# Expert outputs summed by one product per 64 tokens in column tiles, and the first ranked expert's weights asked for one wait sooner

## The chip, the cores and the metric

The kernel runs on one core of one Trainium2 chip. The metric is the device time of one execution in microseconds (us). A core has five engines that work at the same time: TensorE (PE in the profile, its weight loads PEld) multiplies, VectorE (DVE) and ScalarE (ACT) work on elements, GpSimd (POOL) does small steps and the indirect transfers, and SyncE (SP) issues most of the DMA transfers. All of them share 16 DMA engines. All data is float32.

## The reference

Two layers of a decoder trunk, for 1024 prompt tokens and 8 sample tokens that are carried together as 1032 rows of 1024 values. Each layer is a mixer (projection, windowed attention and a gated convolution, output projection), a layer norm, a mixture of experts, and a layer norm again. What the change touches is the end of each layer:

```
def layer_norm(x, g, b):
    mu = xf.mean(-1); var = square(xf - mu).mean(-1)
    return (xf - mu) * rsqrt(var + 1e-5) * g + b
...
gate = p(group) * renormalised p(expert | group)        # top-2 of 32 experts for each token
y = zeros((t, d)).at[flat_tok[order]].add(y_sorted)     # two expert outputs per token, added
x = layer_norm(alpha*x + y)
```

So each of the 1032 tokens has two expert outputs, and the layer's output row is the layer norm of their sum and the residual.

## The kernel before

Tokens are held in nine tiles: eight of 128 rows (`NB` = 8) and a ninth of 8 rows (`NS` = 8). A layer runs in four stages: the input projection, attention and output projection with the first layer norm, 32 experts (gate and up product, hidden, down product), and the closing stage.

**The experts.** Each expert gathers its tokens' rows from the table `ytok` in HBM by an indirect transfer that POOL issues, and scatters its outputs back into it. `ytok` has two copies of each token's row, `k` = 0 and `k` = 1, one for each of the token's two experts; the copy for `k` = 0 already carries the residual. Experts 0 and 1 are the static ones: they are known ahead, and their weights are loaded early. From expert 2 on the experts are ranked by load, and their numbers are read from the table `order`. SP asks for the weights. Ahead of the first ranked expert it waits for `order_ready` and for `xg_in0` and `xg_in1`, which say that the gathered rows of experts 0 and 1 have landed (L476 to L478). The weights of an expert are gate and up (2048 KB each) and down (2048 KB).

**The closing stage.** When all scatters have landed, SP loads the rows back: `first_in(t)` (L516) brings the `k` = 0 rows of tile t into `xin[t]`, `second_in(t)` (L520) the `k` = 1 rows into `second[t]`, each a transfer of 512 KB over 128 partitions. PE adds the two by `outputs_summed` (L556): for each half of 512 columns, a product with the identity for `xin[t]` (L567) and one for `second[t]` (L569), into the same bank of PSUM. From the sum the layer norm is made: statistics (`statistics2`, DVE L1869 and L1872; in the last layer ACT's L1286, L1292 and L1298 for all tiles but the first), 1/sqrt on POOL (L2058, L2063, L2065), a first pass on DVE (`shifted2`, L1881) and a second (`scaled2`, L1887). SP stores the tile (L536). Each engine takes its work strictly in the order in which it is written.

In the layer before the last, only tiles 0 to 4 (`SUMMED` = 5) are added on PE. Tiles 5 to 8 are loaded by `first_in`, and POOL then issues a transfer for each that adds the second rows on the way (`second_added`, L2071). SP issues the loads of tiles 5 to 8 in between the others. There PE has two pairs of banks for the sums, and turns each finished tile for the next layer's projection (`x_turned`, L583): sum 0, sum 1, sum 2, turn 0, sum 3, turn 1, sum 4, turn 2, then the first projection (L595), whose input ACT copies out of PSUM (L1100). In the last layer PE does the nine sums in a row over four pairs of banks.

## Time and profile before

| what | us |
|---|---|
| median of 3 runs | 2174.56 (2174.32 to 2181.47) |
| the profiled execution | 2183.16 |
| its span, first to last instruction | 2181.3 |
| last layer: first load of the closing stage issued, end of the span | 2129.18, 2181.3 |
| layer before: first load issued, first projection of the next layer starts | 1055.99, 1085.27 |
| PE busy | 2072.5 (95% of the span) |

Times in the rows are counted from the span's start. The profiled execution took 8.6 us more than the median, so differences worked out in it are added to the median. A row of the chain of waits says what the end of the program was waiting for at that moment. "PEclk" is the granted clock of TensorE: 1.00 is 2.4 GHz, 0.50 is 1.2 GHz.

### The profile page before, as it was taken

Reading aid. Unit: us, or ns where it says so; the run is one execution under the profiler, and the core shown is the slowest. Engines: PE = TensorE matmul, PEld = TensorE weight load, DVE = VectorE, ACT = ScalarE, POOL = GpSimd, SP = SyncE. Lnnn points to the kernel's source line nnn. Section 1 sums busy time; section 2 is a strip of 40 time slices with the busy share of each in tenths; the row PEclk is TensorE's granted clock in tenths of the full one; section 3 lists DMA queues with packets and bytes.
Section 4 is the critical chain, followed back from the end, with each engine's and each line's share of the span. In section 5 each row is a group of like instructions: output and inputs, shape, how many; then the busy total and the mean of one; then the engine's idle time right before and its main releaser. Section 6 shows DMA issues by size and latency. Waiting matters only on the chain.

```text
span 2181.3 us, 32300 instructions
## 1 busy us (share of the span) xinstructions
PE 2072.5 (95%) x13024; PEld 1221.7 (56%) x13024; DVE 805.1 (37%) x1547; ACT 325.7 (15%) x856; POOL 222.1 (10%) x250
## 2 busy tenths in 40 slices
PE   8999999989999999899799999999999999999986
PEld 5666655565555655455366666555645556554542
DVE  4512166672222222222482123766622221222224
ACT  2011123311111011111010111333001110110103
POOL 1200000000111111110231000000001100111101
PEclk9999999999999999999899999999999999999997
DMA  6601131348999999998634101413689999999956
GB/s 223 193 30 38 41 128 68 113 158 316 360 392 400 414 384 396 392 387 334 231 123 120 39 29 32 158 59 116 228 325 391 399 406 395 392 388 394 379 219 236
DMA packets 77465, 535.92 MB, mean 246 GB/s; under 512 B 14586, under 2 KB 23674, under 8 KB 52386
## 3 DMA queue, kind: packets, MB, share of 16 engines
q1 hardware_dynamic: 64050, 498.37, 59.5%
q0 software_dynamic: 13264, 35.44, 4.8%
q8 instruction: 107, 1.75, 0.3%
q14 instruction: 44, 0.36, 0.0%
HBM read 494.14 MB, written 54.08 MB: 251 GB/s over the span
## 4 chain that ended last, share of the span: by engine, by line
PE 91%; DVE 4%; issue 3%; DMA 1%; ACT 1%; POOL 1%; DVEq 0%; SPq 0%; POOLq 0%
PE ps L925 20%; PE ps L616 19%; PE ps L969 10%; PE ps L763 9%; PE ps L905 6%; PE ps L595 4%; PE ps L893 3%; PE ps L976 3%; PE ps L921 3%; PE ps L949 2%; PE ps L567 1%; PE ps L963 1%; PE ps L569 1%; PE ps L805 1%; PE ps L705 1%
## 5 line engine op out<-in xcount | busy, mean ns | idle before, releaser
L927 PE MATMUL ps<-arena 128*64 128x256 f32 x1920 | 450.9, 391 | 0.0
L925 PE MATMUL ps<-arena 128*64 128x256 f32 x1920 | 450.9, 391 | 0.0
L616 PE MATMUL ps<-arena 128*128 128x344 f32 x1440 | 421.2, 453 | 0.0
L925 PEld LDWEIGHTS ps<-arena 128*64 128x64 f32 x1920 | 255.0, 135 | 175.9 <-issue 23.9
L616 PEld LDWEIGHTS ps<-arena 128*128 128x128 f32 x1440 | 272.0, 190 | 142.9 <-issue 3.6
L969 PE MATMUL ps<-arena 128*64 128x512 f32 x480 | 236.5, 639 | 22.3 <-issue 19.9
L927 PEld LDWEIGHTS ps<-arena 128*64 128x64 f32 x1920 | 254.5, 135 | 0.0
L971 PE MATMUL ps<-arena 128*64 128x512 f32 x480 | 236.8, 640 | 0.0
L763 PE MATMUL ps<-arena 128*128 128x512 f32 x448 | 195.9, 594 | 2.7 <-issue 2.7
L1703 DVE SCALAR_TENSOR_TENSOR arena<-ps,gates,arena 64x256 f32<-64x256 f32 (+1 forms) x128 | 60.9, 476 | 354.9 <-ACT arena L1228 354.9
L1970 POOL DMA_INDIRECT ytok<-arena,gidx x64 | 60.3, 942 | 955.3 <-DVE arena L1731 924.2
L763 PEld LDWEIGHTS ps<-arena 128*128 128x128 f32 x448 | 84.0, 190 | 105.1 <-issue 105.1
L969 PEld LDWEIGHTS ps<-arena 128*64 128x64 f32 x480 | 65.1, 145 | 137.0 <-issue 133.8
L1228 ACT ACTIVATE arena<-ps 64x256 f32<-64x256 f32 (+1 forms) x128 | 48.9, 382 | 618.9 <-PE ps L927 535.7
L905 PE MATMUL ps<-arena 128*32 128x256 f32 x2048 | 129.4, 405 | 10.7 <-DVE arena L1724 9.2
L905 PEld LDWEIGHTS ps<-arena 128*32 128x32 f32 x2048 | 68.2, 112 | 77.4 <-issue 36.2
L1093 ACT COPY arena<-ps 128x344 f32<-128x344 f32 x90 | 40.1, 446 | 361.1 <-PE ps L616 324.1
L1944 POOL TENSOR_SCALAR rstd<-mv 128x1 f32<-128x1 f32 (+1 forms) x18 | 21.6, 1203 | 693.8 <-DVE mv L1353 693.8
L595 PE MATMUL ps<-arena 128*128 128x344 f32 x288 | 86.0, 454 | 5.6 <-ACT arena L1100 5.6
L1362 DVE SCALAR_TENSOR_TENSOR arena<-arena,sinT 32x344 f32<-32x344 f32 x120 | 76.6, 638 | 26.2 <-ACT arena L1093 16.5
L1119 ACT ACTIVATE arena<-arena,sm 128x256 f32<-128x256 f32 x128 | 63.7, 499 | 90.5 <-DVEq L1438 90.5
L595 PEld LDWEIGHTS ps<-arena 128*128 128x128 f32 x288 | 53.6, 190 | 32.3 <-issue 6.5
(262 smaller groups left out, 2133.0 us busy)
## 6 DMA issues: line engine op xcount, KB each, us to landing
arena<-in_w_gate SPq DMA_DIRECT2D x64, 2048.0 KB, 24.0
arena<-in_w_up SPq DMA_DIRECT2D x64, 2048.0 KB
arena<-in_w_down SPq DMA_DIRECT2D x64, 2048.0 KB
arena<-in_w_in SPq DMA_DIRECT2D x36, 512.0 KB, 3.5
ytok<-arena SPq DMA_DIRECT2D x32, 512.0 KB, 3.5
arena<-ytok SPq DMA_DIRECT2D x29, 512.0 KB, 9.3
arena<-out_y_all SPq DMA_DIRECT2D x16, 512.0 KB, 3.5
out_y_all<-arena SPq DMA_DIRECT2D x16, 512.0 KB
```

Of the source, the lines that this page charges most:

```text
L595: last = mm(ps[:, bank, 0:CH], wring[:, c, k * P:(k + 1) * P], xT[:, k, ch * CH:(ch + 1) * CH], start=(k == 0), stop=(k == KD - 1))
L616: last = mm(ps[:, 3 * half + ch, 0:CH], wring[:, slot, k * P:(k + 1) * P], xT[:, k, ch * CH:(ch + 1) * CH], start=(k == 0), stop=(k == KD ...
L763: last = mm(ps[0:rows, 6 + n, :], mix[k], wo[:, k, n * 512:(n + 1) * 512], start=(k == 0), stop=(k == KD - 1))
L893: last = tr(ps[:, k // 4, (k % 4) * P:(k % 4) * P + rows], xg_by_row[slot + 2 * (turn % 2)][0:rows, k], ident[0:rows, 0:rows])
L905: last = mm(ps[QUART * t:QUART * (t + 1), 5, 0:256], xgT[:, slot, k, HALF:MID], w[slot3][q][:, k], start=(k == 0), stop=(k == KD - 1))
L921: last = mm(ps[:, 2 + q, at_c:at_c + 256], xgT[:, slot, k], w[slot3][q][:, k], start=(k == 0), stop=(k == KD - 1))
L925: mm(ps[HALF:P, 2 + q, 0:256], xgT[:, slot, k, 0:HALF], wg_half[slot3][q][:, k], start=(k == 0), stop=(k == KD - 1))
L927: last = mm(ps[0:HALF, 2 + q, 0:256], xgT[:, slot, k, 0:HALF], wu_half[slot3][q][:, k], start=(k == 0), stop=(k == KD - 1))
L969: mm(ps[0:HALF, 6, :], hT[:, f, 0:HALF], wd[slot][:, f, 0:512], start=(f == 0), stop=(f == FD - 1))
L971: last = mm(ps[HALF:P, 7, :], hT[:, f, 0:HALF], wd[slot][:, f, 512:DM], start=(f == 0), stop=(f == FD - 1))
L976: last = mm(ps[QUART * t:QUART * (t + 1), 5, 0:256], hT[:, f, HALF:MID], wd[slot][:, f, t * 256:(t + 1) * 256], start=(f == 0), stop=(f == ...
L1362: last = v.scalar_tensor_tensor(rot[to, i % 2], ztmp[of, r % 3, cols], 2.0 * (q % 2) - 1, sinT[of, cols], ALU.mult, ALU.mult)
```

## The change

The two copies of a token are now added inside one product. A load no longer brings 128 rows of one copy but 64 rows: `both_in(t)` fills the lower 64 partitions of a tile with 64 tokens of copy 0 and the upper 64 with the same tokens of copy 1, `xin[t]` for the first 64 tokens of the tile and `second[t]` for the next. The stationary operand `both` is two identities of 64 on top of each other, so a product over 128 rows gives 64 sums. Two such products, for the two sets of 64 tokens, go to the lower and the upper 64 partitions of one bank. The ninth tile is loaded as 8 and 8 rows into `both_s` and takes a product with `both8`. `both` and `both8` are made once, at the start, by two DVE instructions.

Besides, SP waits only for `xg_in0` ahead of the first ranked expert's weights, and in the layer before the last DVE does the second pass of tile 0 ahead of the statistics of tile 1. The layout of the addresses and the counts of the semaphores follow.

```
 def rows_in(l, t):
-    return 16 + (32 if t < SUMMED else 16) * l
+    return 16 + (64 if t < SUMMED else 16) * l
...
-                for slot in range(2):
-                    sp.wait_ge(s[f"xg_in{slot}"], 16 * (NE // 2 * l + 1))
-                    settle(sp, s["sp_passed"])
+                sp.wait_ge(s["xg_in0"], 16 * (NE // 2 * l + 1))
+                settle(sp, s["sp_passed"])
                 gate_up_in(2, 2, ranked_expert(2))
...
-                def second_in(t):
-                    sp.dma_start(second[t][0:tile_rows(t)], rows_of[T + t * P:T + t * P + tile_rows(t), :]
-                                 ).then_inc(s[f"l2_in{t}"], 16)
+                def both_in(t):
+                    if t == NB:
+                        for k in range(2):
+                            sp.dma_start(both_s[k * NS:(k + 1) * NS], a["ytok"][k, SEQ:T, :]
+                                         ).then_inc(s[f"l2_in{t}"], 16)
+                        return
+                    for tile, r0 in ((xin[t], t * P), (second[t], t * P + HALF)):
+                        for k in range(2):
+                            sp.dma_start(tile[k * HALF:(k + 1) * HALF], a["ytok"][k, r0:r0 + HALF, :]
+                                         ).then_inc(s[f"l2_in{t}"], 16)
...
                 for h in range(2):
-                    cols = slice(h * 512, (h + 1) * 512)
-                    mm(ps[0:rows, 2 * (t % ring) + h, :], ident[0:rows, 0:rows], xin[t][0:rows, cols],
-                       start=True, stop=False)
-                    last = mm(ps[0:rows, 2 * (t % ring) + h, :], ident[0:rows, 0:rows], second[t][0:rows, cols],
-                              start=False, stop=True)
+                    bank, cols = 2 * (t % ring) + h, slice(h * 512, (h + 1) * 512)
+                    if t == NB:
+                        last = mm(ps[0:NS, bank, :], both8[:], both_s[:, cols], start=True, stop=True)
+                    else:
+                        mm(ps[0:HALF, bank, :], both[:], xin[t][:, cols], start=True, stop=True)
+                        last = mm(ps[HALF:P, bank, :], both[:], second[t][:, cols], start=True, stop=True)
...
+            step.mark(v.tensor_tensor(both[:], ident[:, 0:HALF], ident[:, HALF:P], ALU.add))
+            step.mark(v.tensor_tensor(both8[:], ident[0:2 * NS, 0:NS], ident[0:2 * NS, NS:2 * NS], ALU.add))
...
                     for p in range(1, NT):
                         shifted2(p - 1, rows_at[p - 1], p - 1)
+                        if p == 1:
+                            scaled2(0, rows_at[0], 0)
                         statistics2(p, rows_at[p], p)
-                        scaled2(p - 1, rows_at[p - 1], p - 1)
+                        if p > 1:
+                            scaled2(p - 1, rows_at[p - 1], p - 1)
```

SP, the loads of the layer before the last, with the wait for the scatters ahead of the first. Before (L516 is `first_in`, L520 `second_in`):

```order
L516 DMA arena<-ytok 128x1024 [waits ov_out,sc_out0,sc_out1]
L520 DMA arena<-ytok 128x1024
L516 DMA arena<-ytok 128x1024
L520 DMA arena<-ytok 128x1024
L516 DMA arena<-ytok 128x1024 x2
L520 DMA arena<-ytok 128x1024
```

And now (L528 is `both_in`, L517 `first_in`):

```order
L528 DMA arena<-ytok 64x1024 [waits ov_out,sc_out0,sc_out1]
L528 DMA arena<-ytok 64x1024 x7
L517 DMA arena<-ytok 128x1024
L528 DMA arena<-ytok 64x1024 x4
L517 DMA arena<-ytok 128x1024
```

Two loads over 128 partitions for a tile became four over 64, the lower and the upper half of the partitions in turn; the loads of tiles 5 to 8 keep their form and their places between the tiles. In the last layer 16 loads of 128 rows and 2 of 8 became 32 of 64 rows and 2 of 8.

DVE at the same place. Before (L1869 and L1872 are the statistics, L1881 the first pass, L1887 the second):

```order
L1881 SCALAR_TENSOR_TENSOR arena<-ps,mv,lnp 128x1024 [waits l2_stat]
L1869 BN_STATS stat<-ps 128x6 [waits l2_stat,l2_mm]
L1869 BN_STATS stat<-ps 128x6
L1872 BN_AGGR mv<-stat 128x2 [waits dve_step]
L1887 SCALAR_TENSOR_TENSOR arena<-arena,rstd,lnp 128x1024 [waits l2_rstd,l2_used]
```

And now (L1877 and L1880 are the statistics, L1889 the first pass, L1895 the second):

```order
L1889 SCALAR_TENSOR_TENSOR arena<-ps,mv,lnp 128x1024 [waits l2_stat]
L1895 SCALAR_TENSOR_TENSOR arena<-arena,rstd,lnp 128x1024 [waits l2_rstd,l2_used]
L1877 BN_STATS stat<-ps 128x6 [waits l2_stat,l2_mm]
L1877 BN_STATS stat<-ps 128x6
L1880 BN_AGGR mv<-stat 128x2 [waits dve_step]
```

Tile 0's second pass, with its wait for POOL's 1/sqrt, stands ahead of tile 1's statistics; from tile 1 on the order is the old one.

## Rows read from the trace of the kernel before

**Rows 1.** The page, busy time: us, share of the span, instructions.

```profile
PE 2072.5 (95%) x13024; PEld 1221.7 (56%) x13024; DVE 805.1 (37%) x1547; ACT 325.7 (15%) x856; POOL 222.1 (10%) x250
```

**Rows 2.** The chain of waits, last layer's closing stage: start us, us, what.

```profile
2129.57 4.43 DMA arena<-ytok
...
2136.18 1.71 PE ps L569 x2
...
2139.18 0.86 PE ps L569 x2
```

**Rows 3.** Timeline of SP in that stage: start us, us, engine, line, operation.

```profile
2129.18 0.34 SPq L516 DMA_DIRECT2D arena<-ytok  x1
...
2138.98 0.35 SPq L520 DMA_DIRECT2D arena<-ytok  x1
```

**Rows 4.** Timeline of ACT and DVE in that stage, near its end.

```profile
2164.11 1.02 ACT L1286 ACTIVATE arena<-ps 128x1024 f32<-128x1024 f32 x1 [1.13 <-PE ps L569]
...
2166.22 0.20 ACT L1292 ACTIVATE sums<-sums 128x1 f32<-128x1 f32 x1
2167.64 1.01 ACT L1286 ACTIVATE arena<-ps 8x1024 f32<-8x1024 f32 x1 [1.22 <-PE ps L569]
...
2164.12 1.28 DVE L1887 SCALAR_TENSOR_TENSOR arena<-arena,rstd,lnp 128x1024 f32<-128x1024 f32 x1
```

**Rows 5.** A stretch of 2 us there: busy, at the end clock, DMA share, GB/s.

```profile
2144.00:2146.00 2.00, 2.00 (x6) 0.87 (x5) 0.00 (x0) 0.84 (x3) 0.00 (x0) 1.00 1.03 412
```

**Rows 6.** Stretches of 1 us while the two half loads of `wo` move.

```profile
78.00:79.00 1.00, 1.00 (x5) 0.69 (x4) 0.99 (x2) 0.00 (x0) 0.23 (x1) 1.00 1.00 197
...
80.00:81.00 1.00, 1.00 (x5) 0.67 (x4) 0.20 (x1) 0.00 (x0) 0.00 (x0) 1.00 1.12 246
...
87.00:88.00 1.00, 1.00 (x5) 0.70 (x4) 0.99 (x2) 0.00 (x0) 0.49 (x1) 1.00 1.01 406
```

**Rows 7.** DMA issues from 64 to 86 us: times, KB each, median us to landing.

```profile
arena<-in_w_o SPq DMA_DIRECT2D x2, 1024.0 KB, 15.1
```

**Rows 8.** The chain of waits, closing stage of the layer before.

```profile
1056.37 4.57 DMA arena<-ytok
...
1083.20 0.89 PE ps L583 x8
1084.11 1.02 ACT arena L1100
1085.27 4.87 PE ps L595 x16
```

**Rows 9.** Timeline there: POOL's first adding transfer, and DVE's second pass of tile 0.

```profile
1070.52 1.02 POOL L2071 DMA_DIRECT2D arena<-ytok  x1
...
1072.65 1.27 DVE L1887 SCALAR_TENSOR_TENSOR arena<-arena,rstd,lnp 128x1024 f32<-128x1024 f32 x1
```

**Rows 10.** A stretch of 2 us there, with stores and adding transfers.

```profile
1074.00:1076.00 2.00, 2.00 (x12) 1.40 (x11) 2.00 (x3) 0.61 (x1) 1.49 (x2) 1.00 1.04 213
```

**Rows 11.** Timeline of PE: products of 64 columns in pairs, full clock.

```profile
2122.08 0.59 PE L969 MATMUL ps<-arena 128*64 128x512 f32 x1
2122.09 0.59 PE L971 MATMUL ps<-arena 128*64 128x512 f32 x1
2122.51 0.59 PE L969 MATMUL ps<-arena 128*64 128x512 f32 x1
```

**Rows 12.** Stretches of 2 us around a thinly used PE, last expert.

```profile
2116.00:2118.00 2.00, 0.42 (x2) 0.31 (x2) 1.94 (x4) 0.00 (x0) 0.00 (x0) 1.00 0.00 0
2118.00:2120.00 2.00, 1.73 (x4) 0.59 (x6) 0.42 (x2) 0.00 (x0) 0.91 (x1) 0.54 0.00 0
```

**Rows 13.** Around the first ranked expert's weights: SP, PE, and a stretch of 2 us.

```profile
495.67 0.37 SPq L441 DMA_DIRECT2D arena<-in_w_gate  x1
...
508.05 1.13 PE L893 MATMUL ps<-ident,arena 96*128 96x96 f32 x8
...
528.00:530.00 2.00, 2.00 (x20) 1.04 (x16) 0.00 (x0) 0.00 (x0) 0.00 (x0) 1.00 0.00 0
```

More of the change, by code:

```diff
@@ L122, in build @@
         ones = sb("ones", [P, P])
+        both = sb("both", [P, HALF])
+        both8 = sb("both8", [2 * NS, NS])
         upper = sb("upper", [P, P])
@@ L267, in build @@
         xin = [at(29552 + 1024 * t, DM) for t in range(NB)] + [at(27496, DM, parts=NS)]
-        second = [at(14448 + 1024 * t, DM) for t in range(4)] + [at(o, DM) for o in (37744, 38768, 39792, 28528)] \
-            + [at(26464, DM, parts=NS)]
+        second = [at(14448 + 1024 * t, DM) for t in range(4)] + [at(o, DM) for o in (37744, 38768, 39792, 28528)]
+        both_s = at(27496, DM, parts=2 * NS)
         FIRST3 = [(c, ch) for ch in range(NCH) for c in range(3)]
@@ L517, in first_in @@
                                  ).then_inc(s[f"l2_in{t}"], 16)
-                def second_in(t):
-                    sp.dma_start(second[t][0:tile_rows(t)], rows_of[T + t * P:T + t * P + tile_rows(t), :]
-                                 ).then_inc(s[f"l2_in{t}"], 16)
+                def both_in(t):
[8 more added lines that the diff above has]
+                                         ).then_inc(s[f"l2_in{t}"], 16)
                 if l < DEPTH - 1:
                     for t in range(SUMMED):
-                        first_in(t)
-                        second_in(t)
+                        both_in(t)
                         if 0 < t < SUMMED:
@@ L530, in _ @@
                     for t in range(NT):
-                        first_in(t)
-                        second_in(t)
+                        both_in(t)
                 for t in range(NT):
@@ L557, in outputs_summed @@
             def outputs_summed(l, t):
-                rows = P if t < NB else NS
                 ring = 4 if l == DEPTH - 1 else 2
-                pe.wait_ge(s[f"l2_in{t}"], BASE + rows_in(l, t) + 32)
+                pe.wait_ge(s[f"l2_in{t}"], BASE + rows_in(l, t) + (64 if t < NB else 32))
                 if t >= ring:
```

## The prediction

> **What bounds the kernel now.** I read the page's busy times first: PE is busy 95% of the span [rows 1], so only the stretches in which PE waits or does work that can go are worth anything. The chain of waits says where they lie. One is the closing stage of each layer, where the chain holds the landing of the first loads and then PE's sums one after another. I read it stage by stage.
>
> In the last layer SP issues the 18 loads from 2129.18 to 2139.3 [rows 3], the first tile has landed at 2134.0 (2129.57 plus 4.43), and PE does nine sums. A sum is four products of 512 columns, each a row of two records: 1.71 us at the low clock, 0.86 at the full one [rows 2], so 3.43 us for a tile at the full clock. The loads run faster than that: a tile is 2 times 512 KB, 1.05 MB, and at the 412 GB/s of the stage [rows 5] it takes 2.55 us. ACT needs from 2164.11 to 2166.42, 2.3 us, for a tile [rows 4], DVE two passes of 1.28. So **PE bounds the last stage now**, at 3.43 us a tile: ACT starts on tile 7 at 2164.11 and on the ninth at 2167.64 [rows 4]. What follows, 13.7 us to the end of the span, is a tail that the change leaves alone.
>
> In the layer before, the first tile has landed at 1060.94, PE makes five sums with three turned tiles in between, and the first projection starts at 1085.27, after the third turned tile and ACT's copy [rows 8]. From there to the next layer's attention PE is busy nearly all the time, so the start of the projection is the number that counts, and a shift of it shifts all that follows.
>
> **The change, part by part.**
>
> The products. Two products of 64 columns that go to different halves of the partitions run at the same time: the rows of L969 and L971 start 0.01 us apart, and the next pair 0.43 us later [rows 11]. So a pair over 512 columns with its two records takes 0.86 us, and a sum takes 2 times 0.86, 1.72 us at the full clock and 3.4 at the low one, where it took 3.43 and 6.8. PE gives up half of its work in both stages, 1.7 us a tile.
>
> The loads. This is where the change asks for something in return, and it decides the forecast. Each load now reaches 64 partitions. The trace has two such transfers in a row, also with 4 KB runs: the half loads of `wo`, 1024 KB each, the first to the lower and the second to the upper 64 partitions [rows 7]. From 77 to 84 us they move 197 to 209 GB/s in six slices of seven, with all DMA engines shown as busy, while the 128-partition part behind them moves 406 [rows 6]. Only in the slice where the first gives way to the second is it 246 [rows 6]. A transfer over half of the partitions thus runs at half of the rate, and two for different halves overlap where one follows the other. The new loads are 256 KB each, a fourth of these, with the halves in turn, so such a change-over comes every 1.0 to 1.3 us, no longer than the slice in which it showed. Low bound 200 GB/s (nothing gained at a change-over), high bound 412 (the two halves in step, no loss). I take 250, the rate of the change-over, as the row that is most like the new stream. A tile then takes 4.2 us (5.2 at 200).
>
> The Trainium skill states the same under "SBUF — State Buffer", section "Door 1: The DMA port swizzle (why `[64,N]` ≈ `[32,N]`)": 64 partitions reach half of the ports, with an asymptote near 218 GB/s; the rows of `wo` agree. The section "Can I just issue two DMAs to hit both halves?" grants two concurrent half transfers 6% over one; by that rule the stream would run near 210 GB/s, and the time would come near that of the first rival below.
>
> Issuing is no bound: 18 loads were issued in 10.15 us, 0.56 each [rows 3], so the four of a tile take 2.3 us, less than the 4.2 of their data. The stores stand behind all loads in SP's order and delay none of them.
>
> **Last layer at 250 GB/s.** The first tile lands 1.6 us later than before (4.2 less 2.55), at 2135.6, and the eighth seven tiles later, at 2165.0. PE now waits for loads: 1.7 us of work in 4.2. Around 2116 a PE that was busy 0.42 us of 2 was at the low clock in the next slice [rows 12], so I count a sum between 1.72 and 3.4, at 2.6. The eighth sum ends at 2167.6, the ninth can be taken up 2.6 later (ACT's 2.3 would allow little less), at 2170.2, against 2167.64 now: **+2.6 us**. At 200 GB/s the eighth lands at 2136.7 plus 36.7, 2173.4, the result is +11. At 412 it lands at 2151.9, the sum takes 1.72 and ACT 2.3, and the ninth follows at 2155.9: -11.7.
>
> **Layer before at 250 GB/s.** The first tile lands at 1060.9 plus 1.6, 1062.5. Up to the fifth there are four more tiles, 16.8 us, three whole loads of 512 KB (tiles 5 to 7) at 1.28 us each, 3.8, and POOL's adding transfers. Two or three of these are issued by then; the first was issued at 1070.52 [rows 9]. With stores and adding transfers in flight the rate drops to 213 GB/s [rows 10], so one costs up to 2.2 us; I take 3.5 in all, between 0 (they fill idle ports) and 6.6. The fifth tile lands at 1086.6. Then comes the sum at 2.6, the turned tile and ACT's copy with its wait, 1.2 each (0.89 and 1.16 now [rows 8]): the projection starts at 1091.6, 6.3 us later than now. Its first products start after a thinly used PE, some at the low clock: +1, up to 2. Together **+7.3 us**. At 200 GB/s the fifth lands at 1091.7 and the result is +12.4. At 412 the loads don't bind; the five sums take some 8 us less than now, but the waits for DVE's passes between them take half of it back: -4.
>
> The second pass of tile 0, 1.27 us at 1072.65 [rows 9], moved ahead of tile 1's statistics, lets PE turn tile 0 some 1.5 us sooner. That is on the path only where the loads are not; with the fifth tile's landing last, it is worth 0, and it costs 0 for the same reason. If loads keep up, it is worth up to 1.5, which is in the -4.
>
> The weights. SP asked for the first ranked expert's weights at 495.67 [rows 13], when the second static expert's rows had landed. POOL issues the two gathers about 1.5 us apart, so the request comes 1 to 2 us sooner in each layer. Nothing waits for it: the DMA queues run empty at 528 [rows 13], before that expert is reached, and no PE wait on these weights is in the trace. Worth 0, bound -2 a layer. In return 4 MB start beside the second gather; its rows are first used at 508.05 [rows 13], more than 10 us on, so that cover holds and is worth 0; without it, the cost would be the gather's own delay, 1 or 2 us. The two instructions for `both` and `both8` stand in VectorE's start-up and hide behind the first projections: 0.
>
> Sum: 2.6 + 7.3 + 0 = +9.9 us on a span of 2181.3. On the median of 2174.56 that is 2184.
>
> **The rivals.**
>
> Half transfers serialize fully (slower). This is one mechanism, in the closing loads of both layers: the DMA engines that share a port stay in step, so a change-over every microsecond gains nothing and the stream moves at 200 to 220 GB/s. It decides from the point where a tile's loads take longer than the 3.43 us that its sum took, 306 GB/s. For it: the six slices at 197 to 209. Against it: the 246 of the seventh. Price: 11 and 12.4, so 2198 at 200, 2191 at 215.
>
> Half transfers overlap well (faster). Where the lower half's transfer is still running on some DMA engines, others are already on the upper half, and each has a port for itself. Loads then take 2.55 to 3 us, PE's 1.72 is hidden, and the stage is paced by the loads, ACT's 2.3 and DVE's 2.56. For it: the loads are small, and the halves alternate. Against it: no row shows a half transfer above 250. Price: -11.7 and -4, so 2159 at 412; at 350 GB/s some 2165.
>
> Between them, near 300 to 330 GB/s, PE's gain and the loads' loss cancel: 2167 to 2176.
>
> The change doesn't do what it says. The order shows that it does: four 64-row loads a tile, one wait less on SP. What could fail is that the gathered rows land so close together that the weights come no sooner; the time would not show it.
>
> **How the numbers follow.** Forecast, 225 to 290 GB/s, 2177 to 2191: 0.45, with 2184 in its middle. Serialized, 2191 to 2198: 0.25. In between, 2166 to 2176: 0.14. Overlapping well, 2158 to 2165: 0.16. A measurement of this kernel tells 0.5%, 10.9 us, from no change, so faster means below 2163.7 and slower above 2185.4. Faster: most of the last case, 0.15. Slower: the serialized case and somewhat less than half of the forecast's, 0.44. Within: 0.41. For 8 in 10 the range runs from 2162 to 2195, which takes in most of both rivals.
>
> **What would show it.** The stretches of the closing loads should read about 250 GB/s with a DMA share near 1; 200 or 400 there names the rival. PE should wait for `ytok` before nearly every sum in the last layer, tiles coming 4.2 us apart, with the clock going up and down. The projection should start near 6 us later after the first load's issue than the 29.3 us it takes now. In the experts nothing should move but the time of the first ranked request. I am wrong if the rate at the change-overs is not what governs small alternating transfers, or if the low clock costs more than 1 us a sum.

## The result, and the profile after

The changed kernel is **slower**: 2198.3 us median (2189.15 to 2204.53, 14 runs) against 2180.07 us for the kernel before (2174.32 to 2189.01, 14 runs). The ratio is 1.0078, 95% interval [1.0063, 1.0094], some 17 us. The prediction said 2184 with a range up to 2195, so the time lies above the range. Part of that is the base: 2174.56 was the median of three runs, and over 14 runs it is 2180.07, on which the forecast of +9.9 us would be 2190 and the upper end of its range 2200.5. The other part is in the sum: +9.9 forecast, about +17 measured.

The profiled execution took 2202.65 us, its span 2200.8. The page of the changed kernel, busy times, then the costliest form of the new product and the new loads (columns as in the page's parts 5 and 6: line, engine, operation, shape, count, then busy us and mean ns, then the idle time just before them and what ended it; for the loads KB and median us to landing):

```profile
PE 2062.9 (94%) x13020; PEld 1211.5 (55%) x13020; DVE 804.9 (37%) x1549; ACT 324.5 (15%) x856; POOL 221.6 (10%) x250
...
L575 PE MATMUL ps<-arena,both 128*64 128x512 f32 x52 | 38.3, 879 | 48.1 <-DMA arena<-ytok 48.1
...
arena<-ytok SPq DMA_DIRECT2D x52, 256.0 KB, 10.6
```

PE is busy 9.6 us less than in [rows 1], and waits 48.1 us for `ytok` ahead of its sums. The work went, and a wait larger than it came.

The last layer's closing stage, timeline of SP (start us, us, engine, line, operation, count):

```profile
2141.63 20.65 SPq L528 DMA_DIRECT2D arena<-ytok  x32
2162.32 0.85 SPq L523 DMA_DIRECT2D arena<-ytok  x2
```

Stretches of 2 us there (busy us and count of PE, its weight loads, DVE, ACT, POOL, then the granted clock, the DMA share and GB/s):

```profile
2144.00:2146.00 2.00, 0.00 (x0) 0.00 (x0) 0.00 (x0) 0.00 (x0) 0.00 (x0) 0.50 1.02 234
2150.00:2152.00 2.00, 1.93 (x6) 0.26 (x2) 0.04 (x1) 0.00 (x0) 0.00 (x0) 0.65 1.03 229
2152.00:2154.00 2.00, 0.72 (x4) 0.40 (x6) 1.82 (x4) 0.00 (x0) 0.18 (x1) 1.00 1.04 229
```

And the timeline of PE, where the brackets hold the idle time before an instruction and what ended it:

```profile
2148.66 1.09 PE L575 MATMUL ps<-arena,both 128*64 128x512 f32 x1 [12.65 <-DMA arena<-ytok]
2153.28 0.61 PE L575 MATMUL ps<-arena,both 128*64 128x512 f32 x1 [1.36 <-DMA arena<-ytok]
2158.19 1.07 PE L575 MATMUL ps<-arena,both 128*64 128x512 f32 x1 [2.97 <-DMA arena<-ytok]
...
2180.98 0.61 PE L575 MATMUL ps<-arena,both 128*64 128x512 f32 x1 [2.52 <-DMA arena<-ytok]
...
2183.52 3.58 PE L573 MATMUL ps<-arena,both 16*8 16x512 f32 x4
```

All 16 DMA engines are busy (share 1.02 to 1.04). In the stretches of 2 us from 2144 to 2180 they move 223 to 234 GB/s, 229 in the mean, where they moved 412 before [rows 5]. The sums start 4.6 us apart ((2180.98 - 2148.66) / 7), each after a wait for its load. From the first load's issue to the end of the span the stage takes 59.2 us, 52.1 before: **+7.05 us**.

The layer before, timeline of PE, the second to the fifth sum and the first projection (L601):

```profile
1071.30 1.09 PE L575 MATMUL ps<-arena,both 128*64 128x512 f32 x1 [0.83 <-DMA arena<-ytok]
1077.44 1.09 PE L575 MATMUL ps<-arena,both 128*64 128x512 f32 x1 [2.46 <-DMA arena<-ytok]
1085.38 0.61 PE L575 MATMUL ps<-arena,both 128*64 128x512 f32 x1 [2.35 <-DMA arena<-ytok]
1093.51 1.09 PE L575 MATMUL ps<-arena,both 128*64 128x512 f32 x1 [3.54 <-DMA arena<-ytok]
1099.21 4.86 PE L601 MATMUL ps<-arena 128*128 128x344 f32 x16 [1.19 <-ACT arena L1106]
```

The first load there was issued at 1059.51, so the projection starts 39.7 us after it, where it took 29.3 [rows 3, 8 and the table of before]: **+10.4 us**. The two stages together give +17.5 us, which on 2180 is 0.80%: the whole of the measured ratio. What lies outside them has not moved beyond what differs between executions: the first load of the layer before is issued between 1048.7 and 1059.5 in the profiles of all kernels here, though what runs ahead of it differs in nothing but the weights' wait and two short DVE instructions at the start.

The weights, timeline of POOL and SP in the first layer after:

```profile
491.30 1.25 POOL L1968 DMA_INDIRECT arena<-ytok,gidx  x1 [20.46 <-issue]
```

```profile
496.48 0.36 SPq L443 DMA_DIRECT2D arena<-in_w_gate  x1
```

The request comes 5.2 us after the first gather, where it came 7.0 after it (495.67 in [rows 13], the gather at 488.63).

### The profile page after: what moved, and what is told of

Same layout as the page of the kernel before. It is cut to its first block, busy times and chain, and to the rows that moved or that the text cites. A ratio compares the mean times of both kernels' runs of the same rounds, so it can differ in the third digit from the quotient of the medians.

```text
span 2200.8 us, 32318 instructions
## 1 busy us (share of the span) xinstructions
PE 2062.9 (94%) x13020; PEld 1211.5 (55%) x13020; DVE 804.9 (37%) x1549; ACT 324.5 (15%) x856; POOL 221.6 (10%) x250
## 4 chain that ended last, share of the span: by engine, by line
PE 88%; DVE 4%; issue 3%; DMA 2%; SPq 1%; ACT 1%; POOL 1%; DVEq 0%; POOLq 0%
PE ps L931 20%; PE ps L622 19%; PE ps L975 10%; PE ps L769 9%; PE ps L911 6%; PE ps L601 4%; PE ps L899 3%; PE ps L982 3%; PE ps L927 3%; DMA arena<-ytok 2%; PE ps L955 2%; SPq L528 1%; PE ps L969 1%; PE ps L811 1%; PE ps L711 1%
## 5 line engine op out<-in xcount | busy, mean ns | idle before, releaser
L622 PEld LDWEIGHTS ps<-arena 128*128 128x128 f32 x1440 | 272.2, 190 | 142.7 <-issue 3.6
L769 PEld LDWEIGHTS ps<-arena 128*128 128x128 f32 x448 | 84.0, 190 | 105.0 <-issue 105.0
L601 PE MATMUL ps<-arena 128*128 128x344 f32 x288 | 86.0, 454 | 5.6 <-ACT arena L1106 5.6
L575 PE MATMUL ps<-arena,both 128*64 128x512 f32 x52 | 38.3, 879 | 48.1 <-DMA arena<-ytok 48.1
```

The costliest lines, as they stand in the source:

```text
L601: last = mm(ps[:, bank, 0:CH], wring[:, c, k * P:(k + 1) * P], xT[:, k, ch * CH:(ch + 1) * CH], start=(k == 0), stop=(k == KD - 1))
L622: last = mm(ps[:, 3 * half + ch, 0:CH], wring[:, slot, k * P:(k + 1) * P], xT[:, k, ch * CH:(ch + 1) * CH], start=(k == 0), stop=(k == KD ...
L769: last = mm(ps[0:rows, 6 + n, :], mix[k], wo[:, k, n * 512:(n + 1) * 512], start=(k == 0), stop=(k == KD - 1))
```

## The experiments

**The theory:** a transfer that reaches only the lower or the upper 64 partitions runs at half of the rate, and this paces both closing stages. **Its rivals:** the other two edits; the products' new form, with gaps and a low clock; the number and size of the transfers. Two lengths were read from each profile, beside the ratio: P, from the first load's issue in the layer before to the first projection, and Q, from the last layer's first load to the end of the span. "Sum" is the change of P and Q against the kernel before, and in brackets what share of 2180 us it is. P and Q come from one profiled execution each. The closing stages of e2 are those of the kernel before, so its 28.9 and 53.7 show how much they differ between executions: 0.4 and 1.6 us.

| kernel | P | Q | sum | ratio, 95% |
|---|---|---|---|---|
| before | 29.3 | 52.1 | | |
| changed | 39.7 | 59.2 | +17.5 (0.80%) | 1.0078 [1.0063, 1.0094] |
| e1 sums alone | 38.9 | 59.2 | +16.8 (0.77%) | 1.0086 [1.0065, 1.0107] |
| e2 weights alone | 28.9 | 53.7 | +1.2 (0.05%) | 1.0001 [0.9986, 1.0016] |
| e3 split by rows | 43.5 | 60.4 | +22.5 (1.03%) | 1.0103 [1.0083, 1.0124] |
| e4 copy by copy | 123.8 | 183.2 | +225.6 (10.3%) | 1.1054 [1.1028, 1.1080] |
| e5 paired rows | 32.5 | 43.0 | -5.9 (-0.27%) | 0.9981 [0.9969, 0.9992] |
| e6 even and odd | 32.2 | 43.4 | -5.8 (-0.26%) | 0.9988 [0.9976, 1.0000] |
| e7 split by columns | 29.2 | 52.6 | +0.4 (0.02%) | 1.0021 [1.0008, 1.0035] |
| e8 one product | 32.0 | 43.6 | -5.8 (-0.27%) | 0.9966 [0.9951, 0.9981] |
| e9 last layer only | 28.7 | 43.0 | -9.7 (-0.44%) | 0.9965 [0.9949, 0.9980] |
| e10 loads later | 29.6 | 42.0 | -9.7 (-0.45%) | 0.9966 [0.9949, 0.9983] |
| e11 adds later | 25.4 | 42.1 | -13.9 (-0.64%) | 0.9950 [0.9929, 0.9970] |
| e12 halves grouped | 40.2 | 59.5 | +18.2 (0.84%) | 1.0121 [1.0087, 1.0154] |

**e1, the sums alone.** The changed kernel with two edits undone:

```
-                sp.wait_ge(s["xg_in0"], 16 * (NE // 2 * l + 1))
-                settle(sp, s["sp_passed"])
+                for slot in range(2):
+                    sp.wait_ge(s[f"xg_in{slot}"], 16 * (NE // 2 * l + 1))
+                    settle(sp, s["sp_passed"])
...
-                        if p == 1:
-                            scaled2(0, rows_at[0], 0)
                         statistics2(p, rows_at[p], p)
-                        if p > 1:
-                            scaled2(p - 1, rows_at[p - 1], p - 1)
+                        scaled2(p - 1, rows_at[p - 1], p - 1)
```

> The changed kernel with its other two edits undone: the request for the first ranked expert's weights waits for both static experts' rows again, and the second pass of tile 0 follows tile 1's statistics again. Theory (the 64-partition loads bound both closing stages, at about 229 GB/s): nothing of the loss lies in these two edits, so the ratio to the kernel before stays at 1.0078, between 1.006 and 1.009, and the first projection starts 39 to 40 us after the first load's issue. Rival A (a good part of the 19.5 us lies in the early weights, which crowd the second gather and leave layer 0 some 3.5 us late): 1.003 to 1.006. Rival B (the moved second pass holds DVE back in the layer before): the projection starts 2 us or more sooner than in the changed kernel.

1.0086, and P is 38.9: the whole loss is there without the two edits. Rivals A and B fall.

**e2, the weights alone.** The kernel before with the first three lines of that diff the other way round.

> The kernel before with only the weights' wait changed (the first ranked expert's weights are asked for when the first static expert's rows have landed). Theory: no wait depends on it, ratio 1.000, within 0.001. Rival A: the 4 MB crowd the second gather or push later weights, and the stage up to the closing loads of the first layer grows by some 3.5 us, in two layers 2 to 7 us: 1.001 to 1.003.

1.0001: the edit is worth nothing, as predicted. With e1 on the other side, this is shown from both.

**e3, the loads alone.** The products stay, each load is cut into two of 64 partitions (`second_in` likewise):

```
-                    sp.dma_start(xin[t][0:tile_rows(t)], rows_of[t * P:t * P + tile_rows(t), :]
-                                 ).then_inc(s[f"l2_in{t}"], 16)
+                        for r in (0, HALF):
+                            sp.dma_start(xin[t][r:r + HALF], rows_of[t * P + r:t * P + r + HALF, :]
+                                         ).then_inc(s[f"l2_in{t}"], 16)
```

> The kernel before, its four products a tile and its waits kept, but in both closing stages each load of 128 tokens is issued as two transfers of 64 partitions (256 KB each), lower and upper half in turn; tiles 5 to 7 in the layer before stay whole. So the loads are those of the changed kernel without PE's halved work. Theory (half transfers run at about 229 GB/s wherever they stand, a tile in 4.6 us): the last layer's sums come every 4.6 us, its ninth tile reaches ACT 7 to 10 us later than in the kernel before, the first projection of the layer before starts 10 to 13 us later after the first load's issue, ratio 1.008 to 1.011: equal to the changed kernel's or a little worse, since a sum is longer. Rival C (the new form of the products costs the time: pairs on half the columns of the array with gaps and a low clock): the loads alone do nothing, ratio 0.999 to 1.002, rate near 400 GB/s.

Stretches of e3 in the last layer:

```profile
2150.00:2152.00 2.00, 2.00 (x5) 0.87 (x4) 0.38 (x1) 0.00 (x0) 0.00 (x0) 0.82 1.05 229
2152.00:2154.00 2.00, 2.00 (x7) 0.80 (x6) 1.82 (x4) 0.00 (x0) 0.35 (x2) 1.00 1.04 231
```

229 and 231 GB/s again (215 to 236 from 2142 to 2176), with the old products and PE busy all the time in these stretches. The loads alone cost 22.5 us; the changed kernel's 17.5 are these less 5.0 that PE's halved work gives back. Rival C falls.

**e4, one transfer for both copies.** To get 128 partitions per transfer with the new layout:

```
-                        for k in range(2):
-                            sp.dma_start(tile[k * HALF:(k + 1) * HALF], a["ytok"][k, r0:r0 + HALF, :]
-                                         ).then_inc(s[f"l2_in{t}"], 16)
+                        sp.dma_start(tile[:], a["ytok"][:, r0:r0 + HALF, :]
+                                     ).then_inc(s[f"l2_in{t}"], 16)
```

> The changed kernel, but each operand of a product (64 tokens, both copies, 128 rows) comes in one transfer over all 128 partitions, 512 KB, as large as the loads of the kernel before; products and all else as changed. Theory: the loads run near 400 GB/s again, a tile in 2.6 us; in the last layer the ninth tile reaches ACT some 10 us sooner than in the kernel before (first tile 4.8 us after the issue, eight tiles more at 2.6 to 2.9, a sum of 2.6), the layer before gains about 4: ratio 0.992 to 0.995, faster than both kernels. Rival C (the products' form costs): it stays above 1.002 although the loads are fast. Rival D (the two-part source, copy and token, makes a transfer slow whatever its destination): rate 200 to 250 GB/s, ratio near 1.008.

1.1054: none of the cases came near. A stretch of 10 us in e4's last layer, then SP's first issues in the layer before:

```profile
2280.00:2290.00 10.00, 0.00 (x0) 0.00 (x0) 0.00 (x0) 0.00 (x0) 0.00 (x0) 0.50 0.13 52
```

```profile
1057.27 19.67 SPq L527 DMA_DIRECT2D arena<-ytok  x4
1076.98 9.81 SPq L517 DMA_DIRECT2D arena<-ytok  x1
...
1098.59 12.67 SPq L517 DMA_DIRECT2D arena<-ytok  x1
```

A DMA share of 0.13 is two engines of 16, and the rate is an eighth of 412. The source is walked as 2 copies of 64 rows. Issuing alone holds SP for 4.9 us each at first (19.67 / 4), where those of e5 take 0.6 to 0.7. The ordinary loads of tiles 5 and 6 (L517), issued behind such transfers, hold it for 9.8 and 12.7. The next run asks whether the 2 is the cause.

**e5, paired rows.** One transfer again, walked token by token, so that the two copies of a token lie in neighbouring partitions:

```
+                        sp.dma_start(tile[:], a["ytok"][:, r0:r0 + HALF, :].rearrange("k t d -> t k d")
...
-            step.mark(v.tensor_tensor(both[:], ident[:, 0:HALF], ident[:, HALF:P], ALU.add))
+            step.mark(v.tensor_tensor(both[:], ident[:, 0:P:2], ident[:, 1:P:2], ALU.add))
```

> The changed kernel, but each operand (64 tokens, both copies) comes in one transfer of 512 KB whose rows alternate: partition 2i holds copy 0 of token i, partition 2i+1 copy 1, and the matrix of ones and zeros is laid out to match. The source is walked token by token (64 steps of 2 rows), where the transfer of the run before walked copy by copy (2 steps of 64 rows). Theory (in that run the two outermost steps went to 2 DMA engines of 16: DMA share 0.13, 52 GB/s; 64 steps reach all of them, and all partitions are written): rate 380 to 415 GB/s, a tile in 2.6 us; from the last layer's first load issue to the end 41 to 46 us instead of 52.1, the first projection 23 to 27 us after the first load instead of 29.3; ratio 0.992 to 0.996, faster than both kernels. Rival C (the products' form or the low clock costs the time): 0.999 or more in spite of the fast loads. Rival D (any two-part source is slow): rate under 250 GB/s, 1.005 or more.

A stretch of e5 in the last layer:

```profile
2150.00:2152.00 2.00, 1.38 (x8) 0.40 (x6) 1.92 (x3) 1.74 (x6) 0.74 (x2) 1.00 1.04 414
```

414 GB/s with the same bytes and the same two-part source: the order of its steps was what held e4 to two engines. The Trainium skill says how, in "DMA: Bandwidth & Descriptors", section "Why a DMA increments its semaphore by 16 and not by 1": the number of engines is the largest up to 16 that divides the slowest dimension of both access patterns, which is 2 for e4 and 16 here. The trace agrees, with a share of 0.13 and 1.04.

Q is 43.0, inside its 41 to 46. But P is 32.5 where 23 to 27 was expected, and the ratio 0.9981 is above the 0.992 to 0.996. The fifth sum in the layer before waits for its load:

```profile
1081.91 1.08 PE L574 MATMUL ps<-arena,both 128*64 128x512 f32 x1 [5.53 <-DMA arena<-ytok]
```

The last layer gains 9.2 us, the layer before **loses** 3.2 at full rate. That is a new question, taken up in e8 to e11.

**e6, even and odd partitions.** Four transfers of 256 KB as in the changed kernel, with another destination (`both` is laid out as in e5):

```
-                            sp.dma_start(tile[k * HALF:(k + 1) * HALF], a["ytok"][k, r0:r0 + HALF, :]
+                            sp.dma_start(tile[k:P:2], a["ytok"][k, r0:r0 + HALF, :]
```

> The changed kernel with its four transfers of 256 KB and 64 rows a tile, one copy each, but each goes to every second partition (even ones, odd ones) instead of the lower or upper half. Number, size and source of the transfers are the changed kernel's. Theory (what halves the rate is that a transfer reaches only one half of the partitions): rate 380 to 415 GB/s, ratio 0.993 to 0.997; SP's issue of four transfers in 2.6 us now ties with the data, so a little slower than with one transfer an operand. Rival E (the size or number of transfers halves the rate, or 64 partitions do wherever they lie): 220 to 240 GB/s as in the changed kernel, ratio 1.007 to 1.009.

```profile
2151.00:2153.00 2.00, 1.38 (x9) 0.57 (x8) 2.00 (x2) 1.91 (x3) 0.67 (x2) 1.00 1.00 402
```

That is e6's last layer, 402 GB/s (393 to 406 once the stream is under way), and Q is 43.4 instead of 59.2. Only the partitions, and the matrix to match, differ from the changed kernel. Number, size, source and 64 rows a transfer are no cause; **which** 64 is. Rival E falls. By the ratio it missed for the same reason as e5.

**e7, split by columns.** The kernel before, each load cut in two halves of the columns:

```
+                        for c in (0, 512):
+                            sp.dma_start(xin[t][:, c:c + 512], rows_of[t * P:t * P + P, c:c + 512]
+                                         ).then_inc(s[f"l2_in{t}"], 16)
```

> The kernel before, its products and waits kept, with each load of 128 tokens issued as two transfers of 256 KB over all 128 partitions, one for each half of the columns (runs of 2 KB instead of 4 KB); tiles 5 to 7 in the layer before stay whole. As many transfers and bytes as the run with its loads split by rows, which was 1.0103. Theory: 370 GB/s or more, PE stays the bound, ratio 0.999 to 1.002. Rival E (number or size of the transfers): 1.006 or more.

```profile
2136.00:2138.00 2.00, 2.00 (x6) 0.86 (x5) 1.82 (x4) 0.00 (x0) 0.20 (x1) 1.00 1.06 404
```

That is the highest of e7's stretches; from 2134 to 2148 they read 384 to 404 GB/s, where the kernel before has 410 to 424. The rate is some 5% lower, still well over what PE's 3.43 us a tile asks for, and P and Q are as before. The ratio of 1.0021 is a little over the 0.999 to 1.002 expected. P and Q don't explain it, though they come from an execution of 2179.03 us, 4.8 under e7's median, so it stays open. It is far from e3's 1.0103, and rival E falls here too.

**e8, PE's gain alone.** The loads of before, the second copy is not added:

```
-                    mm(ps[0:rows, 2 * (t % ring) + h, :], ident[0:rows, 0:rows], xin[t][0:rows, cols],
-                       start=True, stop=False)
-                    last = mm(ps[0:rows, 2 * (t % ring) + h, :], ident[0:rows, 0:rows], second[t][0:rows, cols],
-                              start=False, stop=True)
+                    last = mm(ps[0:rows, 2 * (t % ring) + h, :], ident[0:rows, 0:rows], xin[t][0:rows, cols],
+                              start=True, stop=True)
```

> The kernel before with its loads, but of each sum only the first copy is taken (two products a tile instead of four, the second copy is not added): PE's work is halved as in the changed kernel, with full-rate loads. It prices PE's gain alone. Theory: the loads (2.6 us a tile) and ACT (2.3) take over from PE's 3.43: from the last layer's first load issue to the end 42 to 45 us instead of 52.1, the first projection 3 to 6 us sooner, ratio 0.992 to 0.995. Rival F (PE's gain is worth little, since the clock falls in its gaps and ACT and DVE stand close behind): 0.997 to 1.000.

The same pattern as e5 with the old loads: Q falls by 8.6 us, P rises by 2.8, and the ratio is 0.9966, between theory and rival F. So the loss in the layer before comes with a faster PE, whatever the loads' form. e8's PE there (third, fourth and fifth sum, with the turns of tiles 0 and 1, L581):

```profile
1066.95 1.96 PE L567 MATMUL ps<-arena,ident 128*128 128x512 f32 x4 [1.18 <-DMA arena<-ytok]
1069.54 1.09 PE L581 MATMUL ps<-ident,arena 128*128 128x128 f32 x8 [0.63 <-DVE arena L1885]
1070.79 1.95 PE L567 MATMUL ps<-arena,ident 128*128 128x512 f32 x4 [0.16 <-DVE arena L1879]
1073.46 1.09 PE L581 MATMUL ps<-ident,arena 128*128 128x128 f32 x8 [0.72 <-DVE arena L1885]
1081.21 3.70 PE L567 MATMUL ps<-arena,ident 128*128 128x512 f32 x4 [6.66 <-DMA arena<-ytok]
```

The kernel before, start of the fifth sum:

```profile
1079.60 1.02 PE L567 MATMUL ps<-arena,ident 128*128 128x512 f32 x2
```

Before, the fifth sum started 23.6 us after the first load (1055.99) without a wait. Here it starts after 26.3 (first load at 1054.94), having waited 6.66 us for its load, and runs at the low clock, 3.70 instead of 1.96. What takes the load's share? The faster PE triggers other transfers sooner: the first adding transfer is issued 11.7 us after the first load (1066.64; before 14.5), the first store 14.6 (1069.58; before 18.0). Both then move while the fifth tile's loads are still on the way. What the DMA queues moved in the first 19 us after the first load shows it (packets, MB, share of the engines' time; q1 holds SP's transfers, q0 POOL's). Before (1055.99 to 1074.99), then e8 (1054.94 to 1073.94), and a stretch of e8:

```profile
q1 hardware_dynamic: 1886, 6.85, 94.5%
```

```profile
q1 hardware_dynamic: 1723, 6.30, 86.6%
q0 software_dynamic: 80, 0.33, 9.3%
```

```profile
1072.00:1074.00 2.00, 1.28 (x7) 0.54 (x6) 1.98 (x3) 0.00 (x0) 1.38 (x2) 1.00 1.05 264
```

The stage's loads are 6.85 MB (13 of 512 KB and one of 32 KB). Before, all of them were through in 19 us, and the adding transfers and stores moved after them. In e8 at least 0.55 MB, about one load, was still missing, and the rate had fallen to 264 GB/s, so the rest took until 26 us. Whether the stores or the adding transfers cost more of it was not told apart.

**e9, the last layer only.** e5's form where `l == DEPTH - 1`, the old one in the layer before:

```
+                    if l < DEPTH - 1:
+                        mm(ps[:, bank, :], ident[:], xin[t][:, cols], start=True, stop=False)
+                        last = mm(ps[:, bank, :], ident[:], second[t][:, cols], start=False, stop=True)
```

> The paired transfers and the products by the matrix of ones and zeros in the last layer alone; the layer before keeps the loads, the four products by the identity and DVE's order of the kernel before. In the run with both, the last stage took 42.97 us from the first load to the end (before 52.12), the layer before 32.5 us to the first projection (before 29.3). Theory (the two stages are independent, the layer before lost 3.2 us by the change although its loads ran at full rate): the last stage stays at 43 us, the layer before returns to 29.3, together -9.1 us, ratio 0.995 to 0.9965. Rival G (the 3.2 us are scatter between executions, or belong to something else than the products and loads of that stage): 0.998, as with both.

Q 43.0 and P 28.7: the stages are independent, and the 3.2 us belong to the layer before. The ratio, 0.9965, is at the edge of the theory's 0.995 to 0.9965, and its interval reaches to 0.9980, so the ratio alone does not exclude rival G; the two lengths carry the verdict.

**e10, the loads of tiles 5 to 8 later.** e5 with this in the layer before:

```
                     for t in range(SUMMED):
                         both_in(t)
-                        if 0 < t < SUMMED:
-                            first_in(SUMMED + t - 1)
+                    for t in range(1, SUMMED):
+                        first_in(SUMMED + t - 1)
```

> The run with paired transfers in both stages, but in the layer before the loads of tiles 5 to 8 are issued behind those of all five summed tiles, not between them. POOL's adding transfers wait for those loads, so they start later as well. Theory (in the paired run the fifth tile landed 25.7 us after the first issue, because the adding transfers and the stores, which a faster PE had triggered 2 to 4 us sooner, took its share of the DMA engines): the fifth tile lands some 17 to 19 us after the first issue and PE no longer waits for it; the projection starts 26 to 28 us after the first load instead of 32.5; ratio 0.994 to 0.997. Rival H (POOL, which now waits longer ahead of each adding transfer, delays the 1/sqrt of the next tile, and the turn takes the place of the landing): 29 to 32 us, 0.997 to 0.998.

The fifth sum no longer waits for its load. P is 29.6, 2.9 better than e5, and rival H has the rest. The run moves both the loads of tiles 5 to 8 and, by their wait, the adding transfers, and it does not say how much each is worth. POOL, DVE and PE of e10 there:

```profile
1073.12 1.02 POOL L2081 DMA_DIRECT2D arena<-ytok  x1 [6.44 <-DVE mv L1879]
1073.85 0.58 POOL L2068 TENSOR_SCALAR rstd<-mv 128x1 f32<-128x1 f32 x1
1074.62 0.57 POOL L2075 TENSOR_TENSOR rstd<-rstd,mhalf 128x1 f32<-128x1 f32 x1 [0.18 <-POOL rstd L2068]
```

```profile
1075.29 1.28 DVE L1894 SCALAR_TENSOR_TENSOR arena<-arena,rstd,lnp 128x1024 f32<-128x1024 f32 x1 [2.74 <-POOL rstd L2075]
```

```profile
1076.63 1.97 PE L588 MATMUL ps<-ident,arena 128*128 128x128 f32 x8 [3.60 <-DVE arena L1894]
```

The adding transfer (L2081) stands on POOL until its tile has landed, and the 1/sqrt behind it (L2068, L2075) is late. (The row names `mv` as what ended the wait, but those statistics (DVE L1879) ended 7.6 us earlier, at 1065.48; the landing of the tile's load is the wait that stands between.) DVE's second pass waits 2.74 us for it, PE's turn 3.60 for the pass. Ratio 0.9966, the theory's upper end.

**e11, the adding transfers later too.** e10 and, on POOL:

```
-                    if l < DEPTH - 1 and p + SUMMED < NT:
-                        second_added(p + SUMMED)
+                    if l < DEPTH - 1 and p == 2:
+                        for t in range(SUMMED, SUMMED + 3):
+                            second_added(t)
+                    if l < DEPTH - 1 and p == 3:
+                        second_added(NB)
```

> As the run before, and POOL issues the first three adding transfers only behind the 1/sqrt of tile 2 and the last behind that of tile 3, so that no 1/sqrt of the first three tiles stands behind a wait for a load. Theory: nothing is left on the way to the projection but DVE's passes; it starts 25 to 26.5 us after the first load, ratio 0.993 to 0.996, a little better than the run before. Rival I (the adding transfers, now late, hold up tiles 5 to 8, and PE waits for them among the projections): the projection starts as early, but the stage up to the last layer's loads grows by 2 us or more over the 1042 to 1044 of the runs so far, ratio 0.997 or more.

e11's PE from the turn of tile 1 to the projection:

```profile
1075.55 1.09 PE L588 MATMUL ps<-ident,arena 128*128 128x128 f32 x8 [0.75 <-DVE arena L1894]
...
1079.48 1.09 PE L588 MATMUL ps<-ident,arena 128*128 128x128 f32 x8 [0.75 <-DVE arena L1894]
1081.76 1.69 PE L600 MATMUL ps<-arena 128*128 128x344 f32 x5 [1.19 <-ACT arena L1105]
```

After the first sum no wait for a load is left, the clock is full in these rows, PE waits for DVE's passes, and P is 25.4. The stage from there to the last layer's loads takes 1043.1 us (before 1043.9), so nothing is paid back later, and rival I falls. The ratio is **0.9950 [0.9929, 0.9970]: faster than both kernels**. Its interval just touches that of e5, so of the step from e5 to e11 the 8.0 us less in P and Q say more than the ratios.

**e12, the halves grouped.** The changed kernel, lower, lower, upper, upper:

```
-                    for tile, r0 in ((xin[t], t * P), (second[t], t * P + HALF)):
-                        for k in range(2):
+                    for k in range(2):
+                        for tile, r0 in ((xin[t], t * P), (second[t], t * P + HALF)):
```

> The changed kernel with the four half transfers of a tile in another order: lower, lower, upper, upper instead of lower, upper, lower, upper. The change-overs from one half of the partitions to the other come half as often. Theory (each change-over lets two transfers overlap for a moment, and that is what lifts the changed kernel's 229 to 234 GB/s over the 197 to 209 of the two long half loads): 212 to 222 GB/s, sums 4.8 to 4.95 us apart, ratio 1.009 to 1.012. Rival J (change-overs gain nothing; 229 is what a half transfer of 4 KB rows from this tensor gives): 229 to 234 GB/s and 1.0078 again. Rival K (longer groups let both halves stream side by side): over 240 GB/s, under 1.006.

```profile
2154.00:2156.00 2.00, 1.48 (x4) 0.59 (x6) 1.82 (x4) 0.00 (x0) 0.56 (x2) 0.50 1.05 215
2156.00:2158.00 2.00, 2.00 (x6) 0.27 (x2) 0.37 (x1) 0.00 (x0) 0.25 (x1) 0.50 1.04 217
2160.00:2162.00 2.00, 1.39 (x8) 0.24 (x4) 0.00 (x0) 0.58 (x1) 0.00 (x0) 1.00 1.03 219
```

These stretches of e12's last layer read 215 to 219 GB/s; all from 2146 to 2182 read 207 to 225, 217 in the mean, and its sums start 4.85 us apart. Fewer change-overs, less rate, as the theory had it: 217 with one change-over per 512 KB, 229 with one per 256 KB, and 197 to 209 in the long half loads of `wo`, which are of another tensor. The ratio, 1.0121, from four runs, is just over the upper end of 1.012; P and Q explain 0.84% of it.

## Why the prediction was right or wrong, point by point

- **What bounds the kernel** held for the last layer: with PE's work halved and full-rate loads, Q falls by 8.6 to 9.2 us (e8, e5). In the layer before, the loads stood so close behind PE that PE's gain alone was a loss (e8). Outside the two closing stages nothing moved.
- **The direction and its cause** held. The loads of half the partitions pace both stages (e3, e6), and of PE's gain only 5.0 us come through (e3).
- **The rate was mis-sized.** The prediction took 250 GB/s for the new loads, the one stretch at a change-over in [rows 6], and called it the row most like the new stream. It measured 229, and the tile took 4.6 us instead of 4.2. **This was the step that failed.** The stretch held a single change-over within 1 us, and its row has a DMA share of 1.12, more than the slice holds, after one of 0.95; over the 2 us from 79 to 81 the mean is 223. So short a stretch says little of a steady stream, and six others read 197 to 209. With 4.58 us a tile (229 GB/s) and all else as it stands, the prediction's own sum gives +5.7 in the last layer and +9.3 in the layer before, +15.0 instead of +9.9: the rate is 5 of the 7.6 us that were missing.
- **The last layer**, +2.6 forecast, +7.05 measured, 4.4 too little. The seven tiles between the first and the eighth took 32.3 us instead of 29.4 (2.9). The first tile came 2.1 us later than before instead of 1.6 (0.5). ACT took up the ninth tile 3.6 us after the eighth sum had ended, not 2.6: PE's ninth sum took 3.58 us at the low clock, while ACT was done with the eighth tile before it (1.0).
- **The layer before**, +7.3 forecast, +10.4 measured, 3.1 too little. The fifth tile was taken up 34.0 us after the first load instead of 30.6. The rate makes 2.0 of this; the other 1.4 lies in what shares the engines with the loads (tiles 5 to 7, adding transfers, stores) and was not split further. From the fifth sum to the projection it took 5.7 us, 6.0 forecast with the low clock's price in it: the sum was at the low clock, but the projection itself at the full one.
- **Low clock in the gaps:** it came, as [rows 12] had suggested, and a sum took between 1.7 and 3.4 us, by the distance of its products. In the last layer it hid behind the loads up to the seventh sum; the eighth took 2.5 us, as counted, and the ninth 3.6.
- **The serialized rival**, 2191 to 2198 us for 200 to 215 GB/s, was the nearest to what happened in time: at 215 GB/s it is +16.4 on its base. It was not quite the mechanism: change-overs do gain, 217 to 229 when they come twice as often (e12).
- The rule of the Trainium skill ("SBUF — State Buffer", section "Can I just issue two DMAs to hit both halves?"), 6% for two concurrent halves, came nearer than the single stretch. Here the steady stream of small alternating halves has 229 against 197 to 209, so about 13%, and the measurement decides.
- **The faster rival was mispriced.** It said -4 in the layer before if the loads kept up. With loads at full rate it was +3.2 (e5) and +2.8 (e8), since nothing in the sum let a faster PE start other transfers sooner. Only with these and the loads of tiles 5 to 8 moved back did -3.9 come (e11). In the last layer it said -11.7 and e5 gave -9.2: the first tile was taken up 0.9 us later than before, and the tiles came 2.73 us apart ((2157.05 - 2137.97) / 7) where 2.55 was counted, which together is 2.2 of the 2.5.
- **The weights' wait** is worth nothing (e2), and so, as far as e1 can tell, is the second pass of tile 0; the pass was not tried alone.

## What to carry to other kernels

When a layout for fewer products asks for loads to half of the partitions, compare the loads' new time with the time that PE gives up, and look for a layout with the same product whose loads reach all partitions: here the copies of a token in neighbouring partitions, with the matrix permuted to match, turned 1.0078 into 0.9981. Take a rate from a steady stream of such transfers, not from one short stretch, and where only a short one is to be had, let the long ones weigh more. A faster engine also triggers what follows it sooner: list the transfers that it releases, and put those that can wait behind the loads that cannot; that took the ratio from 0.9981 to 0.9950.

## What the runs showed of the hardware

- Transfers of 256 KB in turn to the lower and the upper 64 partitions move 223 to 234 GB/s, with all DMA engines shown as busy; two and two 207 to 225. The same transfers to the even and the odd partitions move 393 to 406. It is which partitions a transfer reaches, not how many.
- A transfer whose source is walked in 2 outer steps had a DMA share of 0.13, two engines of 16, and moved 52 GB/s. Its issue held SP for 4.9 us, and that of an ordinary load behind it for up to 12.7 (e4). The same bytes in 64 outer steps moved at 414 (e5).
- Cutting a load by columns into runs of 2 KB cost little: 384 to 404 GB/s, against 410 to 424 whole (e7).
- While adding transfers and stores moved beside the loads, all of them together had 264 GB/s at a DMA share of 1.05 (e8); the loads alone had 412.
